# Sixteen products of two constant tiles ahead of the second norm's first transposes, in a hybrid SSD / RG-LRU / GeGLU block

## The chip, the cores and the metric

The kernel runs on all 8 cores of one Trainium2 chip, as one launch of one program. Each batch row of 4096 positions is shared by two cores: a core computes 2048 positions and, ahead of them, what it needs of the 2048 before. The time is that of the slowest core, in device microseconds. A core has TensorE (matrix products), VectorE, ScalarE, GpSimd and SyncE, which issues most of its DMAs. The engines run on their own and wait for each other by semaphores. A product writes to PSUM, here used as 8 banks of 128x512 float32, or four pairs of banks.

## The reference, cut to what matters

```
h   = rmsnorm(x, mix_pre_norm)
u   = h @ w_in                              # z | x,B,C | dt | lru gate | lru x | merge gates
y_a = ssd_mixer(...)                        # causal conv, chunked SSD scan, gated norm
y_b = rglru_mixer(...)                      # GeLU gate * RG-LRU(conv)
merged = sigmoid(g_a) * (y_a @ w_proj_ssm) + sigmoid(g_b) * (y_b @ w_proj_lru)
x   = x + rmsnorm(merged @ w_out, mix_post_norm)
h   = rmsnorm(x, ffn_pre_norm)              # the second norm
up  = causal_dwconv(h @ w_ffn_up)           # 6144 channels, 3 taps
f   = (gelu(up_gate) * up_val) @ w_ffn_down
x   = x + rmsnorm(f, ffn_post_norm)
```

D_MODEL is 1024, FFN_DIM 3072, the batch 4 by 4096 positions, one layer. Input and output are float32; the kernel's products are of bfloat16 operands but for a few small ones.

## The kernel before

A core goes through eight tiles of 512 positions. Tiles 0 to 3 are the prefix, for the states alone (of tile 3 the last chunk goes through the mixer); tiles 4 to 7 are its own, with all of the block. A tile has four chunks j of 128 positions. `pe_program`, `act_program`, `dve_program`, `pool_program` and `sp_program` write out each engine's order by hand; an event such as ("nm_h", 2, ti, 0) stands for a semaphore's count, and `on(...)` gives the semaphore and the value to wait for. `take(b, ...)` claims PSUM bank b and waits until what was there has been read.

The order in an own tile (`own_tile`) is: the products of w_in with the SSD and LRU work between them, `merges`, `w_out`, `ffn_up`, `ffn_down`. Around the change:

- `w_out` (line 635, 64 products of 128x512) writes chunk j to the pair of banks j, chunk 3 last. For each chunk ScalarE squares it out of PSUM for its mean square, and VectorE scales it and adds it to x_tok (events wo_q, wo_y, wo_x). ScalarE squares the new x_tok, and VectorE makes the normalised h_tok from it (line 1573, event nm_h). There are two buffers of h_tok; chunks 0 and 1 come first, one straight after the other.
- `norm_T(2, ti, j, b)` (line 410) transposes h_tok of chunk j in eight products of 128x128 into bank b. ScalarE (chunks 0 and 2) or VectorE (chunks 1 and 3) copies them to hT or regB (event nm_c), which is what the products of w_ffn_up read.
- `ffn_up` (line 402 in tiles 5 to 7) starts with chunks 0 and 1 alone: for channel groups 0 and 1, gate and value, 32 products of 128x256 (columns 0 to 255 of the tile). Then come the transposes of chunks 2 and 3, then 64 more products of 128x256, then full ones of 128x512. In tile 4 the start is another (`first_up_column`, line 749), and the change leaves it as it is.
- The weights come through four slots that SyncE fills from a copy in DRAM. TensorE waits for a group's slot (`weights`) ahead of its first use; for the first groups of w_ffn_up that wait stands ahead of `norm_T`.

`ident` is a constant 128x128 identity in bfloat16, `bd` holds the block-diagonal LRU weights, [128, 16, 128] in bfloat16, loaded and converted in tile 0 and never written again.

Of the kernel before, what the change touches and what calls it, by code (L numbers as in the profile page):

```python
# [54 lines left out]
class Tally:  # L55
# [8 lines left out]
    def up(self, sem, *event, by=1):  # L64
        self.n[sem] = self.n.get(sem, 0) + by
        self.at[event] = (sem, self.n[sem])
        return self.sems.get(sem), by
# [4 lines left out]
    def on(self, *event):  # L72
        if self.known is None:
            return None, 0
        sem, value = self.known[event]
        return self.sems[sem], value
# [35 lines left out]
def build_program():  # L112
# [24 lines left out]
    def sb(name, shape, dtype):  # L137
        return es.enter_context(nc.sbuf_tensor("s_" + name, list(shape), dtype))
# [4 lines left out]
    ident = consts[:, 0:128]  # L143
# [6 lines left out]
    bd = sb("bd", [128, 16, 128], BF16)  # L150
# [68 lines left out]
    bank = [pair[i // 2][:, i % 2, :] for i in range(8)]  # L219
# [4 lines left out]
    up, on = tally.up, tally.on  # L224
# [86 lines left out]
    def rows_of(j):  # L311
        return slice(0, 2) if j == HALO else slice(0, 128)
# [4 lines left out]
    def wo_chunks(ti):  # L317

        return [HALO, 0, 1, 2, 3] if ti == F0 else [0, 1, 2, 3]

    def wo_pr(ti, j):
        return wo_chunks(ti).index(j) % 4
# [55 lines left out]
    def pe_program(pe):  # L378
        frees = {}

        def take(b, at, *freed):

            for event in frees.get(b, ()):
                pe.wait_ge(*on(*event))
            frees[b] = freed
            where[at] = b
            return bank[b]

        def weights(ti, *g):
            k = len(plan)  # L390
            plan.append((ti, g))
            pe.wait_ge(*on("w_in", k))
            return k, slots[k % NSLOT]
# [8 lines left out]
                mm = pe.do.matmul(out, w[:, kc, co:co + 128], act_T[:, kc, cs], start=(kc == 0), stop=(kc == 7))  # L402
            return mm

        def norm_T(n, ti, j, b):
            take(b, ("nm", n, ti, j), ("nm_c", n, ti, j))
            pe.wait_ge(*on("nm_h", n, ti, j))
            m = 2 if j == HALO else 128
            for kc in range(8):
                mm = pe.do.transpose(bankb[b][:, kc * m:(kc + 1) * m], h_tok[j % 2][rows_of(j), kc * 128:(kc + 1) * 128], ident[rows_of(j), 0:m])  # L410
            mm.then_inc(*up("p_norm", "nm_t", n, ti, j))
# [5 lines left out]
        def dt_in(ti, b):  # L417
            take(b, ("dt", ti), ("dt_b", ti))
            normalised(ti)
            pe.wait_ge(*on("wdt"))  # L420
            for j in range(NJ):
                for kc in range(8):
                    mm = pe.do.matmul(bank[b][:, j * 16:(j + 1) * 16], hT_of(ti)[:, kc, j * 128:(j + 1) * 128], wdt[:, kc, :],
                                      start=(kc == 0), stop=(kc == 7))
            mm.then_inc(*up("p_norm", "dt", ti))
# [227 lines left out]
        def prefix_tile(ti, mode):  # L653
# [9 lines left out]
            to_tokens(ti, 1, 5)  # L663
            ri(ti, 2)
            norm_T(1, nx, 0, 4)
            norm_T(1, nx, 1, 5)
            norm_T(1, nx, 2, 6)
            norm_T(1, nx, 3, 7)
            ri(ti, 3)
# [55 lines left out]
        def up_column(ti, c, gw, vw, a=None):  # L725

            pr = c % 3
            for k, w in ((0, gw), (1, vw)):
                b = 2 * pr + k
                co = (c % 4) * 128  # L730
                if a is None:
                    take(b, ("f", ti, c, k), ("f_free", ti, c))
                    mm = fm(bank[b], w, co, hT_of(ti), slice(0, T))
                else:
                    if a == 0:
                        take(b, ("f", ti, c, k), ("f_free", ti, c))
                    mm = fm(bank[b][:, a * 256:(a + 1) * 256], w, co, hT_of(ti), slice(a * 256, (a + 1) * 256))
            if a != 0:
                mm.then_inc(*up("p_ffn", "f", ti, c))

        def first_up_column(ti, c, gw, vw):

            for k, w in ((0, gw), (1, vw)):
                pr = (2 * c + k) % 4
                for a in range(2):
                    take(2 * pr + a, ("f", ti, c, k, a), ("f_tap", ti, c, k, 1))
                for kc in range(8):
                    for a in range(2):
                        mm = pe.do.matmul(pair[pr][:, a, 0:258], w[:, kc, (c % 4) * 128:(c % 4) * 128 + 128], hTw[:, kc, 256 * a:256 * a + 258],  # L749
                                          start=(kc == 0), stop=(kc == 7))  # L750
            mm.then_inc(*up("p_ffn", "f", ti, c))

        def ffn_up(ti):
            nx = ti + 1
            for c in range(24):
                if c % 4 == 0:
                    gk, gw = weights(ti, "ug", c // 4)
                    vk, vw = weights(ti, "uv", c // 4)
                if ti == F0:
                    if c == 0:  # L760
                        for j in wo_chunks(ti):
                            norm_T(2, ti, j, 3 if j == HALO else 2 * wo_pr(ti, j))
                        pe.wait_ge(*on("nm_c", 2, ti, NJ - 1))
                        pe.wait_ge(*on("nm_c", 2, ti, NJ - 2))
                    first_up_column(ti, c, gw, vw)
                else:
                    if c == 0:
                        norm_T(2, ti, 0, 0)
                        norm_T(2, ti, 1, 2)
                        pe.wait_ge(*on("nm_c", 2, ti, 0))  # L770
                        pe.wait_ge(*on("nm_c", 2, ti, 1))
                        up_column(ti, 0, gw, vw, 0)
                        up_column(ti, 1, gw, vw, 0)
                        norm_T(2, ti, 2, 4)
                        norm_T(2, ti, 3, 6)
                        pe.wait_ge(*on("nm_c", 2, ti, 2))
                        up_column(ti, 2, gw, vw, 0)
                        pe.wait_ge(*on("nm_c", 2, ti, 3))
                    up_column(ti, c, gw, vw, 1 if c < 3 else None)
                    if nx < NT:  # L780
                        if c == 14:
                            norm_T(1, nx, 0, 6)
                            norm_T(1, nx, 1, 7)
                        if c == 17:
                            norm_T(1, nx, 2, 6)
                            norm_T(1, nx, 3, 7)
                        if c == 20:
                            dt_in(nx, 6)
                tally.same(("w_free", gk), ("f", ti, c))
                tally.same(("w_free", vk), ("f", ti, c))  # L790
# [88 lines left out]
        def own_tile(ti):  # L879
# [66 lines left out]
            merges(ti)  # L946
            w_out(ti)
            ffn_up(ti)
            ffn_down(ti)

# [1536 lines left out]
```

## Time and profile before

| what | us |
|---|---|
| median of 3 runs | 1765.73 |
| lowest, highest | 1763.97, 1767.04 |
| span of the profiled execution, slowest core (core 6) | 1764.7 |
| spans of the eight cores | 1756.7 to 1764.7 |
| TensorE busy with products | 1453.8 |
| VectorE busy | 1218.1 |
| ScalarE busy | 1123.5 |

The profile is of one execution, and its times count from the slowest core's first instruction. The granted clock is the share of TensorE's full clock that the throttle let through: 1.00 or 0.50 at any one time, anything between in a mean over a stretch. Products are pipelined and the end of the last one of a row is modelled; starts are measured. An idle time before an instruction is put down to the one that ended last of those that it waited for. A few of the matmul records can be missing, so a count in a row can be a little low.

### The profile page before, as it was taken

To read this page: it belongs to the slowest core of one execution; us is meant where nothing else is said; L and a number is where in the kernel's file an instruction comes from. 1 tells how busy PE (TensorE), PEld (TensorE's weight loads), DVE (VectorE), ACT (ScalarE), POOL (GpSimd) and SP (SyncE) were. 2 spreads that over 40 slices of the span, in tenths; PEclk is the share of its full clock that TensorE was granted. 3 is DMA by queue.
4 is the path that set the end of the run, shared out by engine and by line. 5 is a ranking of instruction groups with operands and counts; after the bars stand their busy time and mean duration, and the time that the engine had idled before them with its cause. 6 is when DMAs were issued, how large, how long until landed. Compare 5 with 4: busy or idle time off the path is not lost.

```text
span 1764.7 us, 26365 instructions; the slowest of 8 cores (1756.7 to 1764.7 us)
## 1 busy us (share of the span) xinstructions
PE 1453.8 (82%) x8647; PEld 771.0 (44%) x8786; DVE 1218.1 (69%) x1765; ACT 1123.5 (64%) x1990; POOL 195.9 (11%) x257
## 2 busy tenths in 40 slices
PE   2557576747888968999788998988989899798998
PEld 2233233323444457654444544444554444345443
DVE  2578887878498457646986684669568565975772
ACT  3489887976798156537983673489367536963651
POOL 5002020200000003200000231000013200000340
PEclk9778777868999989999999999999989999998999
DMA  9999999996122532424227233432633243244332
GB/s 234 195 153 106 139 108 140 108 109 117 55 96 96 191 112 105 167 97 167 96 96 250 108 143 120 177 134 72 214 120 144 96 161 126 106 137 164 141 145 96
DMA packets 79946, 235.87 MB, mean 134 GB/s; under 512 B 5442, under 2 KB 51778, under 8 KB 60356
## 3 DMA queue, kind: packets, MB, share of 16 engines
q1 hardware_dynamic: 31828, 195.09, 31.0%
q0 software_dynamic: 47984, 39.10, 21.2%
q8 instruction: 72, 1.18, 0.3%
q14 instruction: 62, 0.51, 0.1%
HBM read 259.63 MB, written 47.19 MB: 174 GB/s over the span
## 4 chain that ended last, share of the span: by engine, by line
PE 55%; ACT 16%; DVE 14%; issue 12%; DMA 2%; POOL 0%; DVEq 0%; ACTq 0%; POOLq 0%
PE ps_pair L402 33%; PE ps_pair L801 7%; ACT s_gen L998 6%; DVE s_gen L1573 4%; PE ps_pair L493 3%; PE ps_pair L749 3%; PE ps_pair L635 3%; DMA s_slot<-w_in 2%; DVE s_h_tok L1573 2%; ACT L998 2%; ACT s_regA L998 2%; DVE s_gen L1715 1%; ACT s_ya_tok L998 1%; PE ps_pair L816 1%; DVE s_ybuf L1570 1%
## 5 line engine op out<-in xcount | busy, mean ns | idle before, releaser
L1573 DVE SCALAR_TENSOR_TENSOR s_gen<-ps_pair,s_cvec,s_gen 128x510 f32<-128x510 f32 (+3 forms) x690 | 465.5, 741 | 98.3 <-ACT s_edge L998 91.8
L402 PE MATMUL ps_pair<-s_regB,s_slot 128*128 128x512 bf16 (+2 forms) x1926 | 419.3, 374 | 26.9 <-DVE s_gen L1573 14.1
L402 PE MATMUL ps_pair<-s_hT,s_slot 128*128 128x512 bf16 (+2 forms) x1511 | 338.4, 377 | 43.4 <-DVE s_gen L1573 9.9
L998 ACT ACTIVATE s_gen<-ps_pair,s_cvec 128x512 f32<-128x512 f32 x294 | 211.9, 771 | 192.1 <-PE ps_pair L402 143.2
L402 PEld LDWEIGHTS ps_pair<-s_regB,s_slot 128*128 128x128 bf16 x1968 | 193.7, 100 | 238.0 <-issue 44.4
L402 PEld LDWEIGHTS ps_pair<-s_hT,s_slot 128*128 128x128 bf16 x1552 | 151.4, 101 | 213.7 <-issue 68.0
L2212 POOL TENSOR_TENSOR s_regA<-s_gen 128x512 bf16<-128x512 f32 x96 | 124.5, 1297 | 746.0 <-ACT s_gen L998 743.6
L998 ACT ACT_TABLE_LOAD x111 | 142.4, 1283 | 44.5 <-DMA s_x_tok<-x 10.1
L998 ACT ACTIVATE s_ya_tok<-ps_pair 128x512 bf16<-128x512 f32 (+2 forms) x49 | 36.4, 744 | 181.8 <-PE ps_pair L635 98.5
L801 PE MATMUL ps_pair<-s_slot,s_regA 128*128 128x512 bf16 x659 | 148.6, 382 | 3.6 <-POOL s_regA L2212 2.9
L998 ACT ACTIVATE s_gen<-s_gen 128x512 f32<-128x512 f32 (+1 forms) x144 | 112.4, 781 | 18.1 <-DVE s_gen L1573 13.4
L801 PEld LDWEIGHTS ps_pair<-s_slot,s_regA 128*128 128x128 bf16 x672 | 65.9, 98 | 82.4 <-issue 5.7
L410 PE MATMUL ps_pair<-s_ident,s_h_tok 128*128 128x128 bf16 (+1 forms) x392 | 40.3, 269 | 73.1 <-DVE s_h_tok L1573 70.5
L749 PE MATMUL ps_pair<-s_hT,s_slot 128*128 128x258 bf16 x768 | 89.7, 276 | 8.6 <-DVE s_gen L1573 7.5
L998 ACT ACTIVATE s_gen<-ps_pair,s_cst 128x512 f32<-128x512 f32 x128 | 77.4, 688 | 15.1 <-PE ps_pair L477 9.6
L749 PEld LDWEIGHTS ps_pair<-s_hT,s_slot 128*128 128x128 bf16 x768 | 74.3, 99 | 24.0 <-issue 11.9
L1570 DVE TENSOR_TENSOR s_gen<-ps_pair,s_rowb 128x1024 f32<-128x1024 f32 (+2 forms) x33 | 31.4, 963 | 55.9 <-ACT s_ya_tok L998 55.8
L410 PEld LDWEIGHTS ps_pair<-s_ident,s_h_tok 128*128 128x128 bf16 (+1 forms) x392 | 32.0, 121 | 85.2 <-issue 84.4
L998 ACT ACTIVATE s_gen<-s_gen,s_cst 128x512 f32<-128x512 f32 (+1 forms) x72 | 64.0, 921 | 2.5
L2212 POOL TENSOR_TENSOR s_hc_l<-s_halo_l,s_cvec 128x24 f32<-128x24 f32 x8 | 1.9, 242 | 552.4 <-DVE s_gen L1570 463.8
L476 PE MATMUL ps_pair<-s_xcb,s_bd 128*128 128x512 bf16 x43 | 19.2, 447 | 52.3 <-ACT s_xcb L998 45.1
L402 PE MATMUL ps_pair<-s_y_aT,s_slot 128*128 128x512 bf16 (+1 forms) x294 | 60.4, 344 | 1.3 <-DVE s_y_b L1570 0.6
(219 smaller groups left out, 2128.8 us busy)
## 6 DMA issues: line engine op xcount, KB each, us to landing
s_slot<-wscr SPq DMA_DIRECT2D x145, 1024.0 KB, 5.9
s_x_tok<-x SPq DMA_DIRECT2D x36, 512.0 KB, 10.7
wscr<-w_up POOLq DMA_DIRECT2D x12, 1024.0 KB, 82.2
out<-s_x_tok SPq DMA_DIRECT2D x16, 512.0 KB, 3.1
wscr<-w_down POOLq DMA_DIRECT2D x6, 1024.0 KB, 81.4
s_slot<-w_in POOLq DMA_DIRECT2D x4, 1024.0 KB, 50.6
wscr<-w_in POOLq DMA_DIRECT2D x4, 1024.0 KB, 86.7
wscr<-s_slot SPq DMA_DIRECT2D x4, 1024.0 KB, 12.1
```

The source lines that it names most:

```text
L402: mm = pe.do.matmul(out, w[:, kc, co:co + 128], act_T[:, kc, cs], start=(kc == 0), stop=(kc == 7))
L410: mm = pe.do.transpose(bankb[b][:, kc * m:(kc + 1) * m], h_tok[j % 2][rows_of(j), kc * 128:(kc + 1) * 128], ident[rows_of(j), 0:m])
L476: pe.do.matmul(bank[2 * pr], bd[:, ch, :], xcb_of(ti, ch), start=True, stop=True)
L493: mm = pe.do.matmul(bank[b], hT_of(ti)[:, kc, j * 128:(j + 1) * 128], w[:, kc, :], start=(kc == 0), stop=(kc == 7))
L635: mm = pe.do.matmul(bank[b], mergedT[:, kc, j * 128:(j + 1) * 128], w[:, kc, :], start=(kc == 0), stop=(kc == 7))
L749: mm = pe.do.matmul(pair[pr][:, a, 0:258], w[:, kc, (c % 4) * 128:(c % 4) * 128 + 128], hTw[:, kc, 256 * a:256 * a + 258], start=(kc == 0) ...
L801: mm = pe.do.matmul(bank[j], fT[:, kb * 8 + k8, j * 128:(j + 1) * 128], w[:, k8, :], start=(kb == 0 and k8 == 0), stop=(kb == 2 and k8 == 7))
L816: mm = pe.do.matmul(dn_bank(ti, 1, j), fT[:, kb * 8 + k8, j * 128:(j + 1) * 128], ws[kb][:, k8, :], start=(kb == 0 and k8 == 0), stop=(kb ...
L998: return act.do.activation(out=out, in_=in_, func=func, **kw)
L1570: return dve.do.tensor_tensor(out=out, in0=a, in1=b, op=op)
L1573: return dve.do.scalar_tensor_tensor(out=out, in0=a, scalar=s, in1=b, op0=op0, op1=op1)
L2212: return pool.do.tensor_tensor(out=out, in0=a, in1=b, op=op)
```

## The change

`norm_T` gets a parameter `idle`. If it is not zero, then between claiming the bank and the wait for the chunk's h_tok TensorE makes that many products of `ident` and four 128x128 blocks of `bd`, each 128x512, each complete in itself (start and stop), into the bank of the transposes. The transposes overwrite them; nothing reads them. It is 16 at one call: chunk 0 of the second norm in tiles 5, 6 and 7. The wait for `bd` in the new function is one that TensorE has long passed by then.

```diff
+        def idle_products(b, n):
+            pe.wait_ge(*on("bd"))
+            for _ in range(n):
+                pe.do.matmul(bank[b], ident, bd[:, 0:4, :].rearrange("p c d -> p (c d)"), start=True, stop=True)
+
-        def norm_T(n, ti, j, b):
+        def norm_T(n, ti, j, b, idle=0):
             take(b, ("nm", n, ti, j), ("nm_c", n, ti, j))
+            if idle:
+                idle_products(b, idle)
             pe.wait_ge(*on("nm_h", n, ti, j))
...
-                        norm_T(2, ti, 0, 0)
+                        norm_T(2, ti, 0, 0, 16)
                         norm_T(2, ti, 1, 2)
```

TensorE in tile 5, from the last products of the merge on, before (s_regA holds the merged tile, the slots the weights, s_regB the normalised tile):

```order
L402 MATMUL ps_pair<-s_hT,s_slot 128x256 x8
L635 MATMUL ps_pair<-s_slot,s_regA 128x512 x64
L410 MATMUL ps_pair<-s_ident,s_h_tok 128x128 x16
L402 MATMUL ps_pair<-s_regB,s_slot 128x256 x32
L410 MATMUL ps_pair<-s_ident,s_h_tok 128x128 x16
L402 MATMUL ps_pair<-s_regB,s_slot 128x256 x64
```

The same place in the changed kernel, whose lines behind line 404 count 7 more:

```order
L402 MATMUL ps_pair<-s_hT,s_slot 128x256 x8
L642 MATMUL ps_pair<-s_slot,s_regA 128x512 x64
L408 MATMUL ps_pair<-s_bd,s_ident 128x512 x16
L417 MATMUL ps_pair<-s_ident,s_h_tok 128x128 x16
L402 MATMUL ps_pair<-s_regB,s_slot 128x256 x32
L417 MATMUL ps_pair<-s_ident,s_h_tok 128x128 x16
L402 MATMUL ps_pair<-s_regB,s_slot 128x256 x64
```

Sixteen products stand between w_out and the first transposes, and nothing has changed places. Tiles 6 and 7 have the same; the other engines' rows and the rest of TensorE's are what they were.

## Rows read from the trace of the kernel before

**Rows 1.** The page: its first line, and TensorE's line of busy time.

```profile
span 1764.7 us, 26365 instructions; the slowest of 8 cores (1756.7 to 1764.7 us)
...
PE 1453.8 (82%) x8647; PEld 771.0 (44%) x8786; DVE 1218.1 (69%) x1765; ACT 1123.5 (64%) x1990; POOL 195.9 (11%) x257
```

**Rows 2.** TensorE's waits, longest first: total us, times, longest us.

```profile
PE ps_pair L410 <- DVE s_h_tok L1573: 70.5, 31, 24.1
```

**Rows 3.** Timeline, tile 5: start us, us, engine, line, operation [idle before, releaser].

```profile
954.68 6.85 PE L635 MATMUL ps_pair<-s_slot,s_regA 128*128 128x512 bf16 x30
...
964.05 2.47 DVE L1573 SCALAR_TENSOR_TENSOR s_h_tok<-s_x_tok,s_stat,s_rowb 128x1024 bf16<-128x1024 f32 x2
...
965.47 0.61 PE L410 MATMUL ps_pair<-s_ident,s_h_tok 128*128 128x128 bf16 x8 [3.93 <-DVE s_h_tok L1573]
...
966.67 1.01 PE L410 MATMUL ps_pair<-s_ident,s_h_tok 128*128 128x128 bf16 x8 [0.59 <-DVE s_h_tok L1573]
...
968.62 5.68 PE L402 MATMUL ps_pair<-s_regB,s_slot 128*128 128x256 bf16 x32 [0.94 <-DVE s_regB L1586]
...
969.74 1.28 DVE L1573 SCALAR_TENSOR_TENSOR s_h_tok<-s_x_tok,s_stat,s_rowb 128x1024 bf16<-128x1024 f32 x1
...
971.70 1.28 DVE L1573 SCALAR_TENSOR_TENSOR s_h_tok<-s_x_tok,s_stat,s_rowb 128x1024 bf16<-128x1024 f32 x1 [0.67 <-ACT s_stat L998]
...
974.14 1.06 PE L410 MATMUL ps_pair<-s_ident,s_h_tok 128*128 128x128 bf16 x16
...
976.01 7.15 PE L402 MATMUL ps_pair<-s_regB,s_slot 128*128 128x256 bf16 x64 [0.82 <-ACT s_regB L998]
```

**Rows 4.** Timeline, the same place in tile 6, TensorE.

```profile
1291.85 1.01 PE L410 MATMUL ps_pair<-s_ident,s_h_tok 128*128 128x128 bf16 x8 [3.93 <-DVE s_h_tok L1573]
...
1295.00 6.32 PE L402 MATMUL ps_pair<-s_hT,s_slot 128*128 128x256 bf16 x32 [0.94 <-DVE s_hT L1586]
...
1301.15 1.06 PE L410 MATMUL ps_pair<-s_ident,s_h_tok 128*128 128x128 bf16 x16
```

**Rows 5.** Timeline, the same place in tile 7, TensorE.

```profile
1619.22 1.01 PE L410 MATMUL ps_pair<-s_ident,s_h_tok 128*128 128x128 bf16 x8 [3.93 <-DVE s_h_tok L1573]
...
1622.38 6.46 PE L402 MATMUL ps_pair<-s_regB,s_slot 128*128 128x256 bf16 x32 [0.94 <-DVE s_regB L1586]
...
1628.68 1.06 PE L410 MATMUL ps_pair<-s_ident,s_h_tok 128*128 128x128 bf16 x16
```

**Rows 6.** Stretches (us): length, TensorE busy (products), granted clock, DMA share, GB/s.

```profile
947.00:961.00 14.00, 13.17 (x61) 1.00 0.43 175
961.00:965.50 4.50, 0.57 (x4) 1.00 0.37 118
968.60:976.00 7.40, 6.57 (x48) 0.72 0.46 191
976.00:983.20 7.20, 7.15 (x64) 1.00 0.01 2
742.80:747.00 4.20, 2.46 (x35) 1.00 0.80 273
...
174.00:175.50 1.50, 1.50 (x5) 0.53 1.19 107
...
1716.00:1728.00 12.00, 9.12 (x36) 0.86 0.42 162
```

**Rows 7.** Timeline, TensorE in tile 4's down products, transposes between products.

```profile
742.87 1.06 PE L410 MATMUL ps_pair<-s_ident,s_h_tok 128*128 128x128 bf16 x16
745.01 0.61 PE L410 MATMUL ps_pair<-s_ident,s_h_tok 128*128 128x128 bf16 x8 [1.09 <-DVE s_h_tok L1573]
746.21 0.61 PE L410 MATMUL ps_pair<-s_ident,s_h_tok 128*128 128x128 bf16 x8 [0.59 <-DVE s_h_tok L1573]
```

**Rows 8.** Timeline, TensorE early in the kernel, a prefix tile.

```profile
172.88 1.05 PE L501 MATMUL ps_pair<-s_ident,s_regX 128*128 128x128 bf16 x16 [2.14 <-ACT s_regX L998]
```

**Rows 9.** Timeline, TensorE at the first product of tile 6's w_in columns.

```profile
1066.15 1.01 PE L402 MATMUL ps_pair<-s_hT,s_slot 128*128 128x512 bf16 x2 [4.69 <-DVE s_gen L1573]
```

## The prediction

> **What bounds the kernel now.** I read the page's busy shares first, then TensorE's table of waits, then its timeline around the longest kind of wait, and then the granted clock over the same stretches. TensorE is busy 82% of the span, more than any other engine [rows 1], and the longest item in its table of waits is the transposes of line 410, which wait for VectorE's h_tok, 70.5 us in 31 waits, 24.1 us the longest [rows 2]. The three places that the change touches are among them. In own tiles 5, 6 and 7, after the last product of w_out, TensorE idles 3.93 us until norm 2's first chunk is in h_tok [rows 3 to 5]. The wait itself is a chain on other engines: ScalarE's square of the last w_out chunk and what VectorE does after it end with h_tok at 964.05 to about 965.3 in tile 5 [rows 3]. No TensorE work can shorten it.
>
> What can change is what follows. Through w_out the granted clock is 1.00, and in the first part of the wait still 1.00. From 968.60 to 976.00 it is 0.72 on average, and in the next products it is 1.00 again [rows 6]. The chip's two levels are 2.4 and 1.2 GHz, so 0.72 over 7.40 us is 0.28 x 2 x 7.40 = 4.1 us at the lower one. The clock fell after the 3.93 us pause and rose again only after some microseconds of dense products. So the pause costs twice: the wait, and half-speed products behind it. The change aims at the second.
>
> **What the change adds.** Three times sixteen products of 128x512, and nothing on any other engine. At full clock 64 products of 128x256 take 7.15 us [rows 6], 0.112 us each, the last one's longer end included; twice that, about 0.22 us, is one of 128x512, and w_out shows the same (30 in 6.85 us, 0.228 with that end [rows 3]). Sixteen take 16 x 0.22 = 3.5 us. They begin when w_out's last product has been issued and the wait is 3.93 us long, so they end about 0.4 us before h_tok is ready: no delay, as long as one costs under 3.93/16 = 0.246 us. Their bank 0 was read by VectorE as it worked on chunk 0 of w_out, well before the last chunk's products end, and the constants they read were loaded long ago, so neither wait blocks. Each product also loads its weights again; the present products do that too, beside the stream. The bank of the last w_out chunk, from which ScalarE and VectorE read meanwhile, is another one.
>
> **What full clock would give.** In each of the three tiles the stretch from the first half columns (32 products of 128x256) to the next transposes is at half speed for most of its time. It lasts 974.14 - 968.62 = 5.52 us in tile 5, 1301.15 - 1295.00 = 6.15 us in tile 6 and 1628.68 - 1622.38 = 6.30 us in tile 7 [rows 3 to 5]. At full clock it takes half of 7.15 less the last one's longer end, 3.5 us. The differences are 2.0, 2.65 and 2.8 us, 7.5 us in all. Is something else late then? In tile 5 the transposes of chunk 2 would start at 968.62 + 3.5 = 972.1; its h_tok is there at 969.74 + 1.28 = 971.0. Chunk 3's is there at 971.70 + 1.28 = 973.0, so its transposes start at 973.1 and end at 973.7. The products behind wait for chunk 2's copy, which ends 976.01 - 974.14 = 1.87 us after its transposes start [rows 3], at 974.0. The order of events is tight but the gain passes whole. ScalarE and VectorE have little to do between this copy and the first finished column, so all of the FFN shifts with it. The transposes that run at half clock now end 0.4 us sooner, but VectorE is then still busy with the residual of chunk 2 and the copy behind it starts when it did; I count nothing for that.
>
> **Does the clock stay up?** This is the uncertain term. Behind the sixteen products there remain 3.6 us with little work: a rest of the wait, two groups of eight transposes at 965.47 and 966.67, a pause between them and a pause of 0.94 us ahead of the products at 968.62 [rows 3]. The nearest row that speaks for the clock: in tile 4, TensorE does nothing but transposes from 742.87 to 746.8, with pauses of 1.09 and 0.59 us, and the granted clock over 742.80 to 747.00 is 1.00 [rows 6, 7]. The nearest that speaks against: early in the kernel, transposes follow a pause of 2.14 us, and from 174.00 to 175.50, behind them, the clock is at 0.53 [rows 6, 8]. The stretch here has pauses like the first, none over 1.4 us, but half as many transposes. I expect the clock to hold in about two tiles of three on a core, and to fall late in the third.
>
> A late fall costs this much: the shortest low stretch nearby is that of tile 7's second gap, where 1716.00 to 1728.00 has a mean of 0.86, so 0.14 x 2 x 12.0 = 3.4 us at half speed [rows 6], and half of it, 1.7 us, is lost. The sum: 7.5 - 1.7 = 5.8 us for the slowest core. From both sides: all three held 7.5, three late falls 7.5 - 5.1 = 2.4, and zero if the old fall simply stays.
>
> The Trainium skill has a rule against this change. "TensorE: Matmul & The Clock Gate", Part 4: PE-mode transpose, says of the clock's release that a transpose "doesn't count as PE-busy the same way". By it the 3.6 us behind the products would be idle time, as long as today's pause, and the gain near zero. The row of tile 4 [rows 7] speaks against the rule, the early one [rows 8] can be read either way.
>
> **Later places.** TensorE has other gaps after which the clock is low, such as the 4.69 us one at 1066.15, ahead of the next tile's first products [rows 9]. Their low stretches depend on when the gap falls. A tile that begins some microseconds sooner can meet a low stretch shorter or longer by one or two microseconds: plus or minus 1.3 us in each, no sign, which goes into the range. The cores' spans lie between 1756.7 and 1764.7 us [rows 1]; all have the same three waits, so the slowest shifts about like the median one.
>
> **Rivals.**
> (a) The clock holds for the most part: gain 4 to 8.5 us, so 1757.2 to 1761.7. Chance 0.62.
> (b) The fall is only moved: the products keep the clock up during the wait, and it falls in the thin stretch after them, in all three tiles. The half-speed part is 3.4 us long in each instead of 4 to 6. Gain 2.4 us, with the later places 1 to 4: 1761.7 to 1764.7, likeliest 1763.3. For it speaks the fall behind a pause of 2.14 us, shorter than all that is left here taken together [rows 6, 8]. Chance 0.22.
> (c) No effect: transposes hold nothing, or the products between identity and constants keep no clock up. The fall comes as late relative to the half columns as now: gain 0 to 1, 1764.7 to 1765.7. Chance 0.10.
> (d) Slower, by overrun: the products take longer than the wait. It decides from 0.246 us per product. At half clock one takes 2 x 0.22 = 0.44, sixteen 7.0, so the first transposes come 7.0 - 3.9 = 3.1 us late in each tile, 9.3 in all, and the clock would be back by then, so 7.5 returns: 1767.5; if nothing returns, 1775. Against it: the granted clock is 1.00 right up to the wait [rows 6], and everything they need is there before. Chance 0.06, for this and any other loss.
>
> **Numbers.** The profiled execution spans 1764.7 us; the median of the runs is 1765.73, 1.0 above. By the profile 1764.7 - 5.8 = 1758.9, by the median 1765.73 - 5.8, about 1759.9 us. A difference of 0.2% (3.5 us) is about what a measurement of this kernel can tell from no change, so the border of faster is 1762.2. Case (a) is faster, of (b) a small part, 0.04: faster 0.66. The rest of (b) and (c) is within 0.2%, 0.29, and (d) for the most part slower, 0.05. The range takes all of (a), most of (b) and leaves out (d), the edge of (c) and a run of luck in the later places: 1756.5 to 1765.0.
>
> **What would show it.** In the changed profile, tile 5: a group of 16 products of line 408 of about 3.5 us straight behind w_out; the first transposes 3.93 us or less behind the last w_out product, with a rest of wait of some 0.4 us. If the transposes come later than 4.0 us, (d) is at work. Granted clock 1.00 over the 32 half products, and 3.5 us from them to the next transposes, says (a); about 5.2 us and a fall near their start says (b); 5.5 to 6.3 us as now says (c). In (a) the wait for chunk 3's h_tok appears between the two last groups of transposes, some 0.4 us. The prediction is wrong if the clock holds and the tile is no shorter (then something behind, a weight load or VectorE, is late), or if the sixteen products take over 4 us.

## The result and the profile after

The changed kernel takes 1759.89 us (median of 6 runs, 1755.72 to 1854.14), the kernel before 1765.63 us (6 runs, 1763.97 to 1767.04). The ratio is 0.9961, with a 95% interval of 0.9948 to 0.9974: some 6.9 us less, between 4.6 and 9.2. Two of the six runs had one die or both at a lower clock and are left out of the ratio; the median of the other four is 1758.81 us.

The page of the changed kernel, its first line and the line of busy time (for [rows 1]):

```profile
span 1754.2 us, 26600 instructions; the slowest of 8 cores (1749.0 to 1754.2 us)
...
PE 1470.3 (84%) x8834; PEld 770.9 (44%) x8834; DVE 1217.8 (69%) x1765; ACT 1124.0 (64%) x1990; POOL 196.7 (11%) x257
```

TensorE loads weights 48 times more than before (8834 against 8786), and the counts of the other engines are what they were. Its product count can't be compared, as 139 records of products were missing before. In the table of waits the transposes' wait is shorter by 8.5 us only (for [rows 2]; total, times, longest):

```profile
PE ps_pair L417 <- DVE s_h_tok L1580: 62.0, 34, 24.0
```

Three waits are 3.45 us shorter each (3.93 to 0.48, as the next rows show), and three new ones of 0.41 us have come.

What happens in tile 5 now, in the timeline of the slowest core, core 3 (for [rows 3]; start us, us, engine, line, operation, idle before and releaser):

```profile
954.83 4.48 PE L642 MATMUL ps_pair<-s_slot,s_regA 128*128 128x512 bf16 x20
...
959.14 3.62 PE L408 MATMUL ps_pair<-s_bd,s_ident 128*128 128x512 bf16 x16
...
961.82 2.47 DVE L1580 SCALAR_TENSOR_TENSOR s_h_tok<-s_x_tok,s_stat,s_rowb 128x1024 bf16<-128x1024 f32 x2
...
963.24 0.61 PE L417 MATMUL ps_pair<-s_ident,s_h_tok 128*128 128x128 bf16 x8 [0.48 <-DVE s_h_tok L1580]
...
964.43 0.61 PE L417 MATMUL ps_pair<-s_ident,s_h_tok 128*128 128x128 bf16 x8 [0.59 <-DVE s_h_tok L1580]
...
966.23 3.65 PE L402 MATMUL ps_pair<-s_regB,s_slot 128*128 128x256 bf16 x32 [1.19 <-DVE s_regB L1593]
...
969.72 0.61 PE L417 MATMUL ps_pair<-s_ident,s_h_tok 128*128 128x128 bf16 x8
...
970.74 0.61 PE L417 MATMUL ps_pair<-s_ident,s_h_tok 128*128 128x128 bf16 x8 [0.41 <-DVE s_h_tok L1580]
...
971.60 7.15 PE L402 MATMUL ps_pair<-s_regB,s_slot 128*128 128x256 bf16 x64 [0.25 <-ACT s_regB L1005]
```

The sixteen products of line 408 lie in the old wait; of it 0.48 us are left. The 32 half products start at 966.23 and the next transposes at 969.72, 3.49 us later, where it was 5.52 us before. A wait for chunk 3's h_tok, 0.41 us, has appeared. Tiles 6 and 7 show the same; tile 7's half products and the transposes behind them (for [rows 5]; in tile 6, for [rows 4], they are at 1291.10 and 1294.59):

```profile
1614.84 3.65 PE L402 MATMUL ps_pair<-s_regB,s_slot 128*128 128x256 bf16 x32 [1.19 <-DVE s_regB L1593]
1618.33 0.61 PE L417 MATMUL ps_pair<-s_ident,s_h_tok 128*128 128x128 bf16 x8
```

The granted clock over the same stretches of core 3 (for [rows 6]; length, TensorE busy, clock, DMA share, GB/s), with a last row on the first products behind the second gap, of which more below:

```profile
958.90:963.40 4.50, 4.02 (x21) 1.00 0.36 133
966.00:971.60 5.60, 4.71 (x49) 1.00 0.97 321
971.60:979.00 7.40, 7.14 (x64) 1.00 0.02 6
1061.00:1068.00 7.00, 6.27 (x17) 0.57 0.64 221
```

The clock was 0.72 behind the wait and is 1.00 now. With three tiles on eight cores there are 24 such places. Before, the way from the half products to the next transposes was 5.06 to 6.32 us in all of them, 5.92 in the mean; after, it is 3.49 in all.

**Where the time went.** From the last w_out product of tile 5 to the end of the span it was 802.2 us in the mean over the cores and is 795.2 us: 7.0 less. The spans of the two profiled executions differ by more, 10.5 us. Some 1.5 us of that come from ahead of tile 5, where the kernels are alike, and the rest from which core was the slowest. So I compare kernels below by the ratio and by this stretch "from tile 5 on", not by their spans.

**What came back.** TensorE has a second long pause in tiles 5 and 6, 4.7 and 5.0 us, ahead of the sixteen products that start the next tile's columns of w_in [rows 9]. Core 0 before, from that pause on:

```profile
1066.02 1.01 PE L402 MATMUL ps_pair<-s_hT,s_slot 128*128 128x512 bf16 x2 [4.70 <-DVE s_gen L1573]
1067.26 3.84 PE L402 MATMUL ps_pair<-s_hT,s_slot 128*128 128x512 bf16 x13 [0.22 <-issue]
1070.93 3.40 PE L801 MATMUL ps_pair<-s_slot,s_regA 128*128 128x512 bf16 x15
```

Core 0 of the changed kernel:

```profile
1056.38 6.47 PE L402 MATMUL ps_pair<-s_hT,s_slot 128*128 128x512 bf16 x16 [4.70 <-DVE s_gen L1580]
1062.69 1.67 PE L808 MATMUL ps_pair<-s_slot,s_regA 128*128 128x512 bf16 x7
```

The same sixteen products (one record is missing before) took 4.91 us before and take 6.31 now, 1.40 more: the pause is as long as it was, but more of what follows is at half clock. In tile 5, six cores took 4.80 to 4.93 us and cores 2 and 6 took 6.3 and 6.2; now all take 5.71 to 6.36. The mean has risen from 5.22 to 6.11. In tile 6 it was 5.96 and is 5.79. Together 0.7 us were given back.

### The profile page after: what moved, and what is told of

The parts are those of the page before. It is cut to its first block, busy times and chain, and to the rows that moved or that the text cites. A ratio compares the mean times of both kernels' runs of the same rounds, so it can differ in the third digit from the quotient of the medians.

```text
span 1754.2 us, 26600 instructions; the slowest of 8 cores (1749.0 to 1754.2 us)
## 1 busy us (share of the span) xinstructions
PE 1470.3 (84%) x8834; PEld 770.9 (44%) x8834; DVE 1217.8 (69%) x1765; ACT 1124.0 (64%) x1990; POOL 196.7 (11%) x257
## 4 chain that ended last, share of the span: by engine, by line
PE 54%; ACT 15%; DVE 13%; issue 12%; DMA 4%; POOL 0%; DVEq 0%; ACTq 0%; another core or an unknown queue 0%; POOLq 0%; SPq 0%
PE ps_pair L402 32%; PE ps_pair L808 8%; ACT s_gen L1005 6%; DVE s_gen L1580 4%; PE ps_pair L500 3%; PE ps_pair L756 3%; PE ps_pair L642 3%; DMA s_slot<-w_in 2%; DVE s_h_tok L1580 2%; ACT L1005 2%; DMA s_slot<-wscr 2%; ACT s_regA L1005 2%; DVE s_gen L1722 1%; ACT s_ya_tok L1005 1%; PE ps_pair L823 1%
## 5 line engine op out<-in xcount | busy, mean ns | idle before, releaser
L402 PE MATMUL ps_pair<-s_hT,s_slot 128*128 128x512 bf16 (+2 forms) x1552 | 342.5, 376 | 36.0 <-DMA s_slot<-w_in 11.2
L808 PE MATMUL ps_pair<-s_slot,s_regA 128*128 128x512 bf16 x672 | 149.7, 381 | 2.9 <-POOL s_regA L2219 2.9
```

The source lines that it names most:

```text
L808: mm = pe.do.matmul(bank[j], fT[:, kb * 8 + k8, j * 128:(j + 1) * 128], w[:, k8, :], start=(kb == 0 and k8 == 0), stop=(kb == 2 and k8 == 7))
```

## The experiments

My theory was that of the prediction: the clock is kept by what TensorE does in the wait, so that the half products run at full speed, and the rest of the way follows. Against it stood that transposes count for nothing, that a late fall costs a good part, and that later pauses take the gain back. Each ratio is against the kernel before, run on the same chip in the same batch. Its median was 1765.63 us for `after`, 1766.86 for e1 to e4, 1767.15 for e5 to e8 and 1766.74 for e9 to e12. "Fell" counts, in the profile, those of the 24 places where the half products take over 3.6 us to the next transposes.

| label | edit | ratio (95%) | fell | from tile 5 on, us |
|---|---|---|---|---|
| before | | 1 | 24 | 802.2 |
| after | 16 products | 0.9961 (0.9948 to 0.9974) | 0 | 795.2 |
| e1_again | the same again | 0.9964 (0.9952 to 0.9977) | 1 | 795.7 |
| e2_eight | 8 products | 1.001 (0.9991 to 1.003) | 24 | 802.0 |
| e3_thirty_two | 32 products | 0.9983 (0.9972 to 0.9994) | 0 | 799.2 |
| e4_transposes | 64 transposes instead | 0.9957 (0.9942 to 0.9973) | 1 | 795.6 |
| e5_last_tile_only | 16, in tile 7 alone | 0.9982 (0.9972 to 0.9992) | 16 | 800.1 |
| e6_second_gap_only | 21 in the second pause alone | 0.9986 (0.9975 to 0.9996) | 24 | 798.4 |
| e7_both_gaps | 16 and 21 | 0.9951 (0.9938 to 0.9965) | 9 | 792.5 |
| e8_more_gaps | and tile 4, and down products | 0.9969 (0.994 to 0.9997) | 10 | 795.4 |
| e9_pauses_too | 16, 2 and 5 | 0.9962 (0.9933 to 0.9992) | 0 | 795.8 |
| e10_pauses_and_second_gap | 16, 2, 5 and 21 | 0.9929 (0.9902 to 0.9956) | 0 | 790.4 |
| e11_and_last_tile | and 12 in tile 7's down products | 0.9928 (0.9898 to 0.9958) | 0 | 789.0 |
| e12_twelve | 12 products | 0.998 (0.9956 to 1.0005) | | |

The last column is a mean over the cores whose clock was not held down for a long stretch (see the end).

**The change once more.**

> The changed kernel once more, as the measure for the other runs of this batch. Theory A (the products keep the granted clock at 1.00 through the wait, and the thin stretch behind them is too short to lose it): the clock is 1.00 over the 32 half products in all three tiles of nearly all cores, the stretch from them to the next transposes is 3.5 us, and the time is 5 to 8 us below the kernel before. Rival B (it held in the first profile by the luck of where the three tiles fell in time): in this execution some cores and tiles show a fall near the half products, a stretch of about 5.2 us there, and 1.7 us lost for each.

1759.95 us against 1766.86, and the gain from tile 5 on is 6.5 us. One place of 24 fell: core 6, tile 6. Its timeline:

```profile
1290.10 5.32 PE L402 MATMUL ps_pair<-s_hT,s_slot 128*128 128x256 bf16 x32 [1.19 <-DVE s_hT L1593]
1295.26 1.05 PE L417 MATMUL ps_pair<-s_ident,s_h_tok 128*128 128x128 bf16 x16
```

The granted clock there, over the wait and over the half products:

```profile
1283.00:1287.50 4.50, 4.02 (x25) 1.00 0.66 244
1290.00:1295.30 5.30, 5.20 (x33) 0.68 0.66 204
```

This is the late fall of the prediction, seen: the clock is full over the sixteen products and drops in the half products, which cost 5.16 - 3.49 = 1.67 us more. The size that I gave it, 1.7, is right; it is rare, one of 48 in the two profiles, where I had one in three.

**Half as many products.**

```diff
-                        norm_T(2, ti, 0, 0, 16)
+                        norm_T(2, ti, 0, 0, 8)
```

> Eight products in place of sixteen. They end about 2.2 us before the first transposes are ready, so some 5.4 us with little work lie behind them in place of 3.7. Theory A (it is the length of the thin stretch that decides): the clock falls in most or all of the tiles, the stretch from the half products to the next transposes is 5 to 6.2 us as in the kernel before, and the time is 0 to 2 us below the kernel before. Rival B (any dense work in the wait is enough, or the gain has another source such as an engine that is woken by the first product): the gain of sixteen stays, 5 to 8 us.

Eight products bring nothing: 1.001, and all 24 places fell, 5.81 us in the mean against 5.92 before. Core 4, tile 5:

```profile
959.57 1.89 PE L408 MATMUL ps_pair<-s_bd,s_ident 128*128 128x512 bf16 x8
963.67 0.61 PE L417 MATMUL ps_pair<-s_ident,s_h_tok 128*128 128x128 bf16 x8 [2.21 <-DVE s_h_tok L1580]
...
966.82 6.01 PE L402 MATMUL ps_pair<-s_regB,s_slot 128*128 128x256 bf16 x32 [0.94 <-DVE s_regB L1593]
```

From the end of the eight products to the half products there are 966.82 - 961.46 = 5.4 us with two groups of transposes in them. With sixteen it is 966.23 - 962.76 = 3.5 us. So it is not enough that something runs in the wait: half of it gives none of the gain.

**Twice as many.** The same line with 32.

> Thirty-two products: 6.9 us, 3 us longer than the wait. It prices an overrun. Theory A: the clock holds everywhere; the first transposes come at 6.9 to 7.1 us behind the last w_out product in place of 4.1 to 4.3, the second eight directly after them, and the half products start 2.0 us later than with sixteen (the copy of chunk 1 is the next link). So 3 x 2.0 = 6.1 us slower than sixteen, within 2 us of the kernel before. Rival C (the delay of 3 us passes whole, since the copies ahead of chunks 2 and 3 stand in the queues of ScalarE and VectorE behind these transposes): 8 to 9 us slower than sixteen, 1 to 3 us slower than the kernel before.

0.9983: slower than sixteen, still a little faster than before. Core 5, tile 5:

```profile
960.36 7.07 PE L408 MATMUL ps_pair<-s_bd,s_ident 128*128 128x512 bf16 x32
967.26 1.06 PE L417 MATMUL ps_pair<-s_ident,s_h_tok 128*128 128x128 bf16 x16
969.27 3.65 PE L402 MATMUL ps_pair<-s_regB,s_slot 128*128 128x256 bf16 x32 [0.94 <-DVE s_regB L1593]
```

The products run 7.07 us and over the wait's end. The first transposes start 7.12 us behind the last w_out product where it was 4.31, yet the half products only 1.82 us later (9.12 against 7.30), since both h_tok chunks are ready by then and the transposes go in one piece. The clock is kept in all 24 places. This is what the rival of the overrun would cost. Three times 1.82 is 5.5 us; from tile 5 on it takes 4.0 more than with sixteen. Most of the other 1.5 came back at the second pauses: their sixteen products took 5.41 us in tile 5 and 5.20 in tile 6 in the mean, where the changed kernel took 6.11 and 5.79, together 1.3 less.

**Transposes in place of products.**

```diff
-                pe.do.matmul(bank[b], ident, bd[:, 0:4, :].rearrange("p c d -> p (c d)"), start=True, stop=True)
+                for c in range(4):
+                    pe.do.transpose(bankb[b][:, c * 128:(c + 1) * 128], bd[:, c, :], ident)
```

> The sixteen products are replaced by 64 transposes of 128x128 of the same constants into the same bank; they stream as many columns, 64 x 0.056 = 3.6 us, and end in the wait as the sixteen do. Theory A with transposes counted as work: the clock holds as with sixteen products, 3.5 us from the half products to the next transposes, 5 to 8 us below the kernel before. Rival D (transposes do not count, as the Trainium skill says in TensorE: Matmul & The Clock Gate, Part 4): the clock falls in the wait in each tile as in the kernel before, and the time is that of the kernel before within 1 us.

0.9957, as good as the products, and 23 of 24 places kept. Core 0, tile 5:

```profile
958.68 3.74 PE L409 MATMUL ps_pair<-s_ident,s_bd 128*128 128x128 bf16 x64
...
965.77 3.65 PE L402 MATMUL ps_pair<-s_regB,s_slot 128*128 128x256 bf16 x32 [1.19 <-DVE s_regB L1594]
```

The granted clock over the transposes and over the stretch behind them:

```profile
958.60:962.00 3.40, 3.40 (x62) 1.00 0.61 190
962.00:966.00 4.00, 1.86 (x27) 1.00 1.01 354
```

Sixty-four transposes without a product between them hold the clock as well as sixteen products do. The trace does not agree with the rule of the Trainium skill, "TensorE: Matmul & The Clock Gate", Part 4: PE-mode transpose, by which a transpose doesn't count as busy in the same way: by it this kernel would have been as slow as the one before.

**One tile, and the other pause.**

```diff
-                        norm_T(2, ti, 0, 0, 16)
+                        norm_T(2, ti, 0, 0, 16 if ti == NT - 1 else 0)
```

> The sixteen products in tile 7 alone, none in tiles 5 and 6. Theory A (each tile gains by itself what its half-speed products lost): tile 7's stretch from the half products to the next transposes is 3.5 us, tiles 5 and 6 stay at 5 to 6.3 us, and the time is 2.7 to 3.0 us below the kernel before, since behind tile 7's stretch comes no second long gap but one whose low part was 3.4 us in every core before and after. Rival B (the three places give parts of one gain that hangs on where the tiles fall in time): under 1.5 us, or over 4.

Tiles 5 and 6 fell on all cores, tile 7 on none. From tile 7's last w_out product to the end it takes 146.9 us against 149.7: 2.8 us for one place. The half products of tile 7 took 6.17 us in the mean over the cores before and take 3.49, which is 2.68, and they start 0.16 earlier. Tile 7 has no second pause of this kind behind it, and gives nothing back.

```diff
-                        norm_T(2, ti, 0, 0, 16)
+                        norm_T(2, ti, 0, 0)
...
             kb, wb = weights(nx, "xb", 2)
+            take(7, ("idle", ti), ("nm_c", 1, nx, 3))
+            idle_products(7, 21)
             xb_pair(nx, 0, wb)
```

> No products in the norm wait; instead 21 of them (4.6 us) in TensorE's other long wait of each own tile but the first and the last, ahead of the next tile's first products, into bank 7, which is free there. Theory A (a wait of 4.7 us there, too, lets the clock fall, and 3 to 6 us of dense work behind it run at half speed; a tile's earlier start in the changed kernel makes that part longer and so gives back some of the gain): the clock holds behind this gap, the time is 3 to 5 us below the kernel before (1.4 to 2.8 us in each of two tiles). Rival E (what runs at half speed there is covered by VectorE's and ScalarE's work for the next tile): within 1 us of the kernel before.

The second pause alone, filled in tiles 5 and 6, gives 0.9986, and 3.8 us from tile 5 on. Its sixteen products take 3.47 us in tile 5 and 3.45 in tile 6 on every core, where they took 5.22 and 5.96 in the mean.

**Both.** The change and the second part of the diff above.

> The changed kernel with the 21 products in the second gap as well. Theory A: the gains add, and nothing is given back behind the second gap: 8.0 us of the three norm waits and 2 x 2.8 us of the two second gaps, so 11 to 13.5 us below the kernel before, 5 to 6 below the changed one. Rival E: within 1 us of the changed kernel.

0.9951, and 792.5 us from tile 5 on, another 2.7 below the change. Core 1, behind the second pause of tile 5, and then the half products of tile 6:

```profile
1058.96 4.70 PE L408 MATMUL ps_pair<-s_bd,s_ident 128*128 128x512 bf16 x21
1063.82 3.63 PE L402 MATMUL ps_pair<-s_hT,s_slot 128*128 128x512 bf16 x16 [0.16 <-DVE s_gen L1582]
...
1291.10 5.09 PE L402 MATMUL ps_pair<-s_hT,s_slot 128*128 128x256 bf16 x32 [1.19 <-DVE s_hT L1595]
```

The second pause gives back nothing any more. But nine of the 24 first places now fell late, 1.4 to 1.7 us each, all in tiles 6 and 7, with code there that is the same to the instruction as in the changed kernel, where none fell. What differs is when the stretch comes.

The time since the core's start does not decide it. In e7 the last w_out product of tile 6 comes at 1281.54 us on core 3, which kept its clock, and at 1281.44 on core 6, which did not. The rows speak for the time since the clock last rose. In tiles 6 and 7 of after, e1_again and e4_transposes that is the rise behind the second pause of the tile before. On core 6 of e1_again, for one, the granted clock from 1065.0 to 1066.0 us is 0.78 and then 1.00, so it rose at 1065.4. The last w_out product of the next tile comes 215.5 to 216.8 us behind the rise in 46 of the 48 places of these three runs, and all of them kept their clock. In the two that fell it comes 217.1 us (e4_transposes, core 1) and 217.4 us (e1_again, core 6) behind. In e7 the clock neither falls nor rises at the second pause, so this distance is no longer the same on every core and tile. No run was made to force it, so this is a reading and not shown.

**More pauses.** To e7, products ahead of tile 4's transposes of the second norm (18, 24, 7 and 5 ahead of chunks 0 to 3) and twelve in the last tile's down products, which I put ahead of block 2 of the first half.

```diff
+                    if kb == 2:
+                        take(7, ("idle", ti), ("nm_c", 2, ti, 3))
+                        idle_products(7, 12)
                     down_block(ti, 0, kb)
```

> As the run before, with products also in the last tile's wait ahead of its third down block (12, for a wait of 2.9 us) and in tile 4's waits of the second norm (18, 24, 7 and 5 ahead of the transposes of chunks 0, 1, 2 and 3). Theory A: the low stretch of 3.4 us in the last tile goes, 1.7 us, and in tile 4 that of 17 us, of which 2.8 us lay over dense products, 1.4 us: some 3 us below the run before, 14 to 16.5 us below the kernel before. Rival C (an overrun or a bank that comes free late makes a product stand in the way): slower than the run before.

By the ratio, 0.9969 (0.994 to 0.9997), it can't be told from e7. From tile 5 on it takes 795.4 us (cores 4 to 7), 2.9 more. Two things went wrong. The twelve stand where TensorE waits for nothing. Core 4:

```profile
1704.69 10.48 PE L808 MATMUL ps_pair<-s_slot,s_regA 128*128 128x512 bf16 x40 [2.89 <-POOL s_regA L2224]
1715.22 2.54 PE L408 MATMUL ps_pair<-s_bd,s_ident 128*128 128x512 bf16 x11
```

The wait of 2.89 us stands ahead of the block, and the twelve are pure cost, 2.5 us. And tile 4 gained nothing: from its last w_out product to that of tile 5 it takes 340.6 us against 340.8. A later pause shows where a part went. Core 4 of the changed kernel, then of this one, and this one's granted clock there:

```profile
700.10 7.35 PE L756 MATMUL ps_pair<-s_hT,s_slot 128*128 128x258 bf16 x64 [2.76 <-DVE s_gen L1580]
```

```profile
697.57 8.98 PE L756 MATMUL ps_pair<-s_hT,s_slot 128*128 128x258 bf16 x64 [2.77 <-DVE s_gen L1585]
```

```profile
695.00:708.00 13.00, 9.98 (x73) 0.87 0.29 108
```

The same 64 products behind the same pause, 2.5 us earlier in the span: 7.35 us at full clock in the one, 8.98 with a part at half clock in the other.

**The short pauses of the thin stretch.** To the change, two products ahead of chunk 1's wait and five ahead of the wait for its copy.

```diff
-                        norm_T(2, ti, 1, 2)
+                        norm_T(2, ti, 1, 2, 2)
+                        take(4, ("idle", ti), ("nm_c", 2, ti, 1))
+                        idle_products(4, 5)
                         pe.wait_ge(*on("nm_c", 2, ti, 0))
```

> The changed kernel with 2 more products between the two first groups of transposes and 5 more between the second group and the half products, in pauses of 0.8 and 1.35 us; so no thin stretch is left behind the sixteen. Theory A (a late fall is a matter of when the thin stretch comes, and only that stretch causes it): no fall near the half products in any tile of any core, where the changed kernel's two profiles show one in 48; the time is that of the changed kernel within 2 us, since it lost hardly any. Rival C (the added products delay the transposes or the half products): the half products start later than 7.30 us behind the last w_out product, 0.2 to 1 us slower for each tile.

0.9962, and 795.8 us from tile 5 on: no different from the change, where nothing fell that could be saved. But in tile 6 of cores 5 and 7 the last w_out product comes 217.5 us behind the rise, later than in the two places that fell with the pauses open, and both kept their clock.

> The same with the 21 products in the second gap. The kernel with both gaps but open pauses lost 1.5 to 1.7 us to late falls in 9 of 24 places. Theory A: with the pauses filled these go too; 24 places of 24 at 3.5 us, and the time is 1 to 3 us below that kernel's, 10.5 to 13 us below the kernel before. Rival F (the gain of the second gap is small by itself and the late falls are not what hid it): within 1 us of the kernel with both gaps.

With the second pause filled too (the diffs of e9 and of e6's second part), nothing fell, where nine had in e7. 790.4 us from tile 5 on, 2.1 below e7: nine late falls of 1.6 us on eight cores are 1.8. The ratio is 0.9929; its interval overlaps that of e7, so the pair is told apart by its rows and not by its ratios. The open short pauses went with 19 late falls in 48 places once the second pause was filled (e7 and e8), the filled ones with none in 48 (e10 and e11). So what is left of the thin stretch decides over the late fall, and the short pauses are worth filling once the second one is.

**The last tile, in its right place.** To e10, twelve products ahead of the wait that the row of 2.89 us shows:

```diff
                 if j == 0 and ti > F0:
+                    if ti == NT - 1 and h == 0 and kb == 0:
+                        take(7, ("idle", ti), ("nm_c", 2, ti, 3))
+                        idle_products(7, 12)
                     pe.wait_ge(*on("ff_fix", ti))
```

> As the run before, with 12 products in the last tile's wait of 2.9 us, ahead of the wait for the edge columns in its first down block (an earlier run had them ahead of the third block, where TensorE does not wait, and they cost 2.5 us). Theory A: the low stretch of 3.4 us behind that wait goes, 1.7 us below the run before. Rival C (12 take 2.6 us plus their end, and the wait is no longer than that): within 0.5 us.

The fastest of all: 1752.5 us against 1766.74, 0.9928 (0.9898 to 0.9958), and 789.0 us from tile 5 on, 1.4 below e10. By the ratio alone the two can't be told apart. Its page's first line, then the timeline of tile 5 on core 4, the slowest:

```profile
span 1750.9 us, 26750 instructions; the slowest of 8 cores (1747.3 to 1750.9 us)
```

```profile
965.73 0.59 PE L408 MATMUL ps_pair<-s_bd,s_ident 128*128 128x512 bf16 x2
...
966.92 1.24 PE L408 MATMUL ps_pair<-s_bd,s_ident 128*128 128x512 bf16 x5
968.27 3.65 PE L402 MATMUL ps_pair<-s_regB,s_slot 128*128 128x256 bf16 x32
```

The granted clock of that core over the first place in tile 5, over the second pause, and over the last tile's:

```profile
961.00:975.00 14.00, 12.60 (x102) 1.00 0.67 226
1058.00:1075.00 17.00, 16.82 (x81) 1.00 0.34 124
1700.00:1715.00 15.00, 14.69 (x70) 1.00 0.58 210
```

**Twelve products.** The line of e2 with 12.

> Twelve products in place of sixteen. They end about 1.3 us before the first transposes, so 4.5 us with little work lie behind them. Theory A (the longer the thin stretch the more often the clock falls in it): between the two, late falls in a third to all of the 24 places, each 1.5 to 2.8 us, and a time between that of sixteen and that of eight, 2 to 5 us below the kernel before. Rival B (a threshold between eight and sixteen that twelve is above): no falls, the time of sixteen.

By its interval this one is inconclusive. Its ratio, 0.998 (0.9956 to 1.0005), lies between those of eight and sixteen, and the interval takes in the one of sixteen and nearly the one of eight. Its profile is of an execution in which every core was at a clock of 0.81 for 200 us or more, so the table has no counts for it; in 17 of the 24 places a part of the half products was at half clock. The ten runs in the ratio took 1763.03 to 1766.36 us, and the ten of the changed kernel (`after` and e1_again, not all on the same chip) 1755.72 to 1761.6. That speaks for most of the gain setting in between twelve and sixteen, but where exactly was not settled.

## Why the prediction held, and where it did not

I predicted 1759.9 us and a gain of 5.8; the medians differ by 5.7 and the ratio gives 6.9 (4.6 to 9.2). The case was (a). The total is nearer than its parts. That the median came out at 1759.89 is luck in two ways: errors of the sum cancelled, and the median takes in the two runs that the ratio leaves out, without which it is 1758.81.

- **The sixteen products fit.** Predicted 3.5 us in a wait of 3.93, rest 0.4. Measured 3.62 with the last one's end, rest 0.48; the first transposes start 4.31 us behind the last w_out product's start, as before. Nothing is delayed. e3 shows what it would cost if it were.
- **Full clock over the half products.** Predicted 2.0, 2.65 and 2.8 us, 7.5 in all, with 3.5 us to the next transposes. Measured 3.49 in every place. Over all cores that is 3 x (5.92 - 3.49) = 7.3. Chunk 3's wait is there, 0.41 us where 0.4 was foretold.
- **The earlier start, counted as nothing.** Wrong, if small. The half products start 7.30 us behind the last w_out product instead of 7.46. I had VectorE busy until the time at which it used to start chunk 1's copy. But the transposes of chunk 1 are at full clock now, and the copy does begin sooner: 0.16 us a tile, 0.5 in all.
- **Does the clock stay up?** This term failed in its size. One tile in three was to fall late, at 1.7 us. The fall costs that (1.67), but one place of 48 fell. The early row at [rows 8], on which I leaned for it, has a pause of 2.14 us in one piece; here no piece was above 1.19. I had given it too much weight.
- **Later places, "no sign".** This failed too, the other way. Tile 5's second pause took back 0.9 us in the mean and tile 6's gave 0.2. Six of eight cores had been lucky there, and after the change none was. The row for this stood in the trace: core 0's sixteen products took 4.91 us where those of core 6, the slowest and the only one that I read, took 6.22. A place where most cores are on the good side can only lose by being moved.
- **The sum.** 7.3 + 0.5 - 0.7 = 7.1 us, measured 7.0 in the mean from tile 5 on. The prediction's 7.5 - 1.7 = 5.8 had a loss at the first place that hardly ever comes, and left out one at the second that does.
- **The rivals.** (b), the fall only moved, is out at sixteen products, but with eight all places fell and nothing was gained, and in e7 nine fell late. (c), no effect, is out, and so is its reason: transposes alone hold the clock (e4). (d) needed products slower than 0.246 us; they took 0.22.

Two things stay open: where between eight and sixteen products the gain begins, and why in e7 nine places fell that keep their clock in the changed kernel. That filling the short pauses ends it was shown. That the moment at which the stretch comes, counted from the last rise of the clock, is what differs is read from equal code and from the distances given with e7, and was not forced by a run of its own.

## What to carry to other kernels

A wait of a few microseconds on TensorE costs more than itself if the granted clock over the dense products behind it is half: fill it with products that nobody reads, as many as end just before the releaser does, and fill what is left of short pauses behind it too. Then look at every later pause on every core, not only on the slowest, since their low stretches move with the schedule and can take back what was won. Products put where TensorE doesn't wait are pure cost, 0.22 us each here.

## What was not expected of the hardware

- **Transposes hold the clock.** 64 of them took 3.74 us at 1.00 and did what sixteen products do (e4).
- **The same pause is followed by full clock or by a stretch at half clock.** 2.76 us ahead of 64 products that take 7.35 us, and 2.77 us ahead of the same that take 8.98 (e8).
- **Half a fill is no half gain.** Eight products, 1.89 us of a wait of 3.9, left the time where it was (1.001, 0.9991 to 1.003).

A third level came besides. I had said that the clock is 1.00 or 0.50. In e8 cores 0 to 3, and in e10 cores 4 and 5, were at 0.81 for 117 to 139 us in all, on core 1 of e8 in one piece and on the others in two to thirteen, with half clock between them. It came on a pair of cores: over 1660 to 1680 us of e8, each core's time counted from its own start, cores 0 and 1 were at 0.81 and cores 2 and 3 of the same die at 1.00, and the 0.81 of those two lay in the first 280 us. The spans and mean clocks of e10, and a stretch of core 0 in e8:

```profile
core 0: 1745.8 us, clock 0.941
...
core 4: 1761.4 us, clock 0.924
core 5: 1764.8 us, clock 0.922
```

```profile
1660.00:1680.00 20.00, 20.00 (x77) 0.81 0.41 141
```

The Trainium skill, "TensorE: Matmul & The Clock Gate", Part 1, tells of a limiter that takes the whole die to 13/16 of its clock, which is 0.81, once three of its cores run dense products, and holds it while the load lasts. The level agrees. The rest does not: in e8 and e10 two cores of a die were at 0.81 while the other two were at 1.00, and in e11 TensorE was busy for 59.7 to 60.0 of the 60 us from 1640 to 1700 us on all eight cores, at a clock of 1.00.
